# Start of a decoder block on 8 cores: x before c, c spread by TensorE, the norm folded into the turning product, modulation columns on GpSimd

**Profile.** How to read it: one execution, slowest core, us unless ns; L and a number is a source line. 1 busy time by engine, 2 the same in 40 slices (tenths; PEclk the granted TensorE clock), 3 DMA queues, 4 the chain that set the end, 5 groups by cost and what they waited for, 6 DMA issues and landing times. The chain is left out here.

```text
span 408.1 us, 5200 instructions; the slowest of 8 cores (403.0 to 408.1 us)
## 1 busy us (share of the span) xinstructions
PE 358.9 (88%) x1870; PEld 305.3 (75%) x1870; DVE 304.4 (75%) x444; ACT 251.0 (62%) x370; POOL 35.5 (9%) x46
## 2 busy tenths in 40 slices
PE   0463999999999999888969999989959999999993
PEld 0453788899999999566857798778747888887882
DVE  1399889679984998966674334349978999998984
ACT  2655655166563346858896823345838887887762
POOL 0169000000020000100003600000000000000000
PEclk9996899999999999999898999999968999999998
DMA  7999899995789779986000007469957999999941
GB/s 204 328 324 251 265 264 339 308 329 154 257 257 330 228 235 277 331 296 217 1 2 0 2 0 225 188 182 294 336 222 211 306 317 340 343 334 297 338 191 51
DMA packets 26572, 95.64 MB, mean 234 GB/s; under 512 B 2801, under 2 KB 2801, under 8 KB 26546
## 3 DMA queue, kind: packets, MB, share of 16 engines
q1 hardware_dynamic: 26546, 95.31, 72.9%
HBM read 94.77 MB, written 0.52 MB: 234 GB/s over the span
## 5 line engine op out<-in xcount | busy, mean ns | idle before, releaser
L169 ACT ACTIVATE whi<-raw 128x1024 fp32r<-128x1024 f32 (+2 forms) x57 | 58.4, 1036 | 46.1 <-PE ps L193 30.6
L176 DVE TENSOR_TENSOR wlo<-raw,whi 128x1024 fp32r<-128x1024 f32 (+2 forms) x57 | 67.1, 1196 | 11.9 <-ACT whi L169 11.6
L176 DVE TENSOR_TENSOR wlo<-xraw,whi 128x1024 fp32r<-128x1024 f32 x54 | 65.0, 1222 | 7.6 <-ACT whi L169 6.8
L169 ACT ACTIVATE whi<-xraw 128x1024 fp32r<-128x1024 f32 x54 | 56.5, 1058 | 13.9 <-PE ps L193 13.6
L191 PE MATMUL ps<-whi,uhi 128*128 128x296 f32 (+3 forms) x176 | 59.4, 338 | 3.2 <-DVE wlo L176 3.2
L192 PE MATMUL ps<-wlo,uhi 128*128 128x296 f32 (+3 forms) x176 | 58.9, 335 | 0.0
L193 PE MATMUL ps<-whi,ulo 128*128 128x296 f32 (+3 forms) x176 | 58.8, 334 | 0.0
L191 PE MATMUL ps<-uhi,whi 128*128 128x512 f32 (+1 forms) x96 | 35.4, 369 | 7.0 <-DVE ulo L510 7.0
L254 DVE SCALAR_TENSOR_TENSOR ada_raw<-ada_raw,csil 128x1024 f32<-128x1024 f32 x32 | 38.7, 1249 | 0.0
L191 PEld LDWEIGHTS ps<-whi,uhi 128*128 128x128 f32 x176 | 33.1, 188 | 7.2 <-DVE wlo L176 5.2
L191 PE MATMUL ps<-whi,u2hi 128*128 128x512 f32 x88 | 37.1, 422 | 1.0 <-DVE u2lo L1294 1.0
(11 more groups left out here) (262 smaller groups left out, 700.0 us busy)
## 6 DMA issues: line engine op xcount, KB each, us to landing
xraw<-in_panels SPq DMA_DIRECT2D x54, 512.0 KB, 10.5
raw<-in_panels SPq DMA_DIRECT2D x50, 512.0 KB, 8.9
ada_raw<-in_w_ada SPq DMA_DIRECT2D x16, 1024.0 KB, 9.0
gsig<-in_w_ada SPq DMA_DIRECT2D x8, 1024.0 KB, 9.0
arena<-in_x SPq DMA_DIRECT2D x4, 1024.0 KB, 12.8
ada_raw<-in_panels SPq DMA_DIRECT2D x8, 512.0 KB, 9.8
raw<-in_panels SPq DMA_DIRECT2D x4, 384.0 KB, 12.7
raw<-in_panels SPq DMA_DIRECT2D x3, 444.0 KB, 10.9
```

The source lines that it names most:

```text
L169: act.activation(m.whi[:, n % SLOTS, 0:width(n)], raw(m, n), ACT.Copy).then_inc(m.w_hi, 1)
L176: dve.tensor_tensor(m.wlo[:, n % SLOTS, 0:width(n)], raw(m, n), m.whi[:, n % SLOTS, 0:width(n)], ALU.subtract).then_inc(m.w_lo, 1)
```

**Starting point.**

| what | value |
|---|---|
| time, median of 3 | 408.74 us (408.52 to 409.75) |
| profiled execution, slowest core (core 4) | span 408.1 us |
| the eight cores | 403.0 to 408.1 us |
| TensorE, VectorE, ScalarE, GpSimd busy | 88%, 75%, 62%, 9% |
| moved by DMA | 95.64 MB, mean 234 GB/s |
| first product of the keys on TensorE | 36.97 us after the start |

**Task.**

```python
ada = jax.nn.silu(c) @ w_ada[l] + b_ada[l]
sh1, sc1, gt1, sh2, sc2, gt2 = [a[:, None, :] for a in jnp.split(ada, 6, axis=-1)]

u = rmsnorm(h, g_mix[l]) * (1.0 + sc1) + sh1      # h = x, 1024 x 1024
z = u @ w_in[l]                                   # keys, values, latents, queries, gates
...
h = h + gt1 * (y @ w_out[l])                      # after the mixing of both branches
u2 = rmsnorm(h, g_ffn[l]) * (1.0 + sc2) + sh2
...                                               # FFN, then the last rmsnorm
```

**Change tried.** x is loaded first, and of the constants only the identity with it; the rest of the constants comes behind the third `w_ada` pair. The row c, the bias columns and the positions are loaded by ScalarE's queue. c is loaded as one row and spread over the partitions by two TensorE products with ones; sigmoid and product read it from there. VectorE no longer multiplies x by the norm: it scales the identity (128x128) and TensorE multiplies x by that. The sums that make the shift and scale columns go from VectorE to GpSimd, ahead of its angles. The weight panels of the keys are issued behind pairs 0, 2, 4, 6, not 1, 3, 5, 7.

```diff
         @block.sync
-            sp.dma_start(csil[:, :], io.c.partition_broadcast(P)).then_inc(c_landed, 16)
             for i in range(4):
                 sp.dma_start(xs[:, 2 * i:2 * i + 2, :], ...).then_inc(x_landed[i], 16)
                 if i == 0:
-                    sp.dma_start(m.const[:, :], io.const).then_inc(const_landed, 16)
-                    sp.dma_start(m.cols[:, :], io.cols).then_inc(cols_landed, 16)
-                    sp.dma_start(pos_i[:, :], io.positions).then_inc(pos_landed, 16)
+                    sp.dma_start(m.const[:, 0:P], io.const[:, 0:P]).then_inc(ident_landed, 16)
             for n in range(FIRST):
                 ada_load(sp, n)
-                if n % 2:
+                if n % 2 == 0:
                     load_panel(sp, m, P_KM + n // 2)
+                if n == 2:
+                    sp.dma_start(m.const[:, P:NCONST], io.const[:, P:NCONST]).then_inc(const_landed, 16)
...
         @block.gpsimd
+            pool.wait_ge(cols_landed, 16)
+            c = COLS["b_sc1"][0]
+            own.then(pool.tensor_scalar(m.cols[:, c:c + 2 * KT], m.cols[:, c:c + 2 * KT], 1.0, 1.0, ALU.add, ALU.mult))
             for i in range(NC // 2):
...
+            for k in range(KT):
+                pool.wait_ge(ada_done, k + 1)
+                pool.tensor_scalar(aff[:, KT + k:KT + k + 1], m.ada[:, 2 * k:2 * k + 1], col(m, "b_sh1", k), 1.0, ALU.add, ALU.mult).then_inc(aff_ready, 1)
+                pool.tensor_scalar(aff[:, k:k + 1], m.ada[:, 2 * k + 1:2 * k + 2], col(m, "b_sc1", k), col(m, "g_mix", k), ALU.add, ALU.mult).then_inc(aff_ready, 1)
+
+            pool.wait_ge(const_landed, 16)
...
         @block.scalar
-            csig = conv[:, 1, CONV:CONV + D]
-            act.wait_ge(c_landed, 16)
-            act.activation(csig, csil[:, :], ACT.Sigmoid).then_inc(c_sig, 1)
+            act.dma_start(csil[0:1, :], io.c).then_inc(c_landed, 16)
+            act.dma_start(m.cols[:, :], io.cols).then_inc(cols_landed, 16)
+            act.dma_start(pos_i[:, :], io.positions).then_inc(pos_landed, 16)
+            act.wait_ge(c_spread, 1)
+            act.activation(csil[:, :], banks(m, 6, D), ACT.Sigmoid).then_inc(c_sig, 1)
...
         @block.vector
-            dve.tensor_tensor(csil[:, :], csil[:, :], conv[:, 1, CONV:CONV + D], ALU.mult).then_inc(c_sil, 1)
+            dve.tensor_tensor(csil[:, :], csil[:, :], banks(m, 6, D), ALU.mult).then_inc(c_sil, 1)
...
-            def normed(t):
+            def scaled(t):
+
                 dve.wait_ge(rms_ready, t // 2 + 1)
-                dve.tensor_scalar(xs[:, t, :], xs[:, t, :], m.stat[:, NC + t:NC + t + 1], None, ALU.mult).then_inc(x_normed, 1)
+                if t >= 4:
+                    dve.wait_ge(x_turned, t - 3)
+                dve.tensor_scalar(diag[:, t % 4, :], m.ident, m.stat[:, NC + t:NC + t + 1], None, ALU.mult).then_inc(x_normed, 1)
...
             for t in range(4):
-                normed(t)
-            turned(0)
-            normed(4)
-            normed(5)
-            turned(1)
-            turned(2)
-            normed(6)
-            normed(7)
-            turned(3)
+                scaled(t)
+                if t >= 2:
+                    turned(t - 2)
+            for t in range(4, 6):
+                scaled(t)
+                turned(t - 2)
+            scaled(6)
+            scaled(7)
             dve.wait_ge(c_sil, 1)
...
-            affine(0)
+            ada_pair(dve, 0)
             low(P_KM, 1)
-            affine(1)
+            ada_pair(dve, 1)
...
         @block.tensor
-            pe.wait_ge(const_landed, 16)
+            pe.wait_ge(c_landed, 16)
             pe.wait_ge(ready, 4)
+            for half, c in enumerate(HALVES):
+                mm = pe.matmul(banks(m, 6 + half), m.ones[0:1, :], csil[0:1, c], start=True, stop=True)
+            mm.then_inc(c_spread, 1)
...
-                    mm = pe.transpose(banks(m, 2 * (t % 3), D)[:, k * P:(k + 1) * P], xs[:, t, k * P:(k + 1) * P], m.ident)
+                    mm = pe.matmul(banks(m, 2 * (t % 3), D)[:, k * P:(k + 1) * P], xs[:, t, k * P:(k + 1) * P], diag[:, t % 4, :], start=True, stop=True)
```

More of the change, by code:

```diff
@@ L218, in stage_project @@
         xs = kn(m.arena[:, 0:NC * D], NC)
-        cols_landed, const_landed, rows_landed = sem("cols_landed"), sem("const_landed"), sem("rows_landed")
+        cols_landed, ident_landed, const_landed, rows_landed = sem("cols_landed"), sem("ident_landed"), sem("const_landed"), sem("rows_landed")
+        c_spread = sem("c_spread")
+        diag = m.sq[:, :, :].rearrange("p a n -> p (a n)").rearrange("p (a n) -> p a n", n=P)
         pos_landed = sem("pos_landed")
@@ L227, in stage_project @@
         x_turned, u_ready, ulo_ready = sem("x_turned"), sem("u_ready"), sem("ulo_ready")
-        aff_ready, b_ready = sem("aff_ready"), sem("b_ready")
+        aff_ready = sem("aff_ready")
         km_done, km_drained, conv_tap, conv_acc = (sem(n) for n in ("km_done", "km_drained", "conv_tap", "conv_acc"))
@@ L346, in _ @@
                     act.wait_ge(sq_done, t - 1)
-                elif t:
-                    act.wait_ge(c_sil, 1)
                 act.activation(temp[:, t % 2, :], xs[:, t, :], ACT.Square, accum_out=m.stat[:, t:t + 1]).then_inc(sq_done, 1)
@@ L471, in _ @@
             dve.wait_ge(c_sig, 1)
-            dve.tensor_tensor(csil[:, :], csil[:, :], conv[:, 1, CONV:CONV + D], ALU.mult).then_inc(c_sil, 1)
-            dve.wait_ge(cols_landed, 16)
-            c = COLS["b_sc1"][0]
-            dve.tensor_scalar(m.cols[:, c:c + 2 * KT], m.cols[:, c:c + 2 * KT], 1.0, None, ALU.add).then_inc(b_ready, 1)
-            def normed(t):
+            dve.tensor_tensor(csil[:, :], csil[:, :], banks(m, 6, D), ALU.mult).then_inc(c_sil, 1)
+            dve.wait_ge(ident_landed, 16)
+            def scaled(t):
                 dve.wait_ge(rms_ready, t // 2 + 1)
-                dve.tensor_scalar(xs[:, t, :], xs[:, t, :], m.stat[:, NC + t:NC + t + 1], None, ALU.mult).then_inc(x_normed, 1)
+                if t >= 4:
+                    dve.wait_ge(x_turned, t - 3)
+                dve.tensor_scalar(diag[:, t % 4, :], m.ident, m.stat[:, NC + t:NC + t + 1], None, ALU.mult).then_inc(x_normed, 1)
             def turned(t):
@@ L486, in _ @@
             for t in range(4):
-                normed(t)
-            turned(0)
-            normed(4)
-            normed(5)
-            turned(1)
-            turned(2)
-            normed(6)
-            normed(7)
-            turned(3)
-            dve.wait_ge(c_sil, 1)
[L498 to L506, removed]
+                scaled(t)
[6 more added lines that the diff above has]
+            scaled(7)
+            dve.wait_ge(c_sil, 1)
             def u_low(k):
@@ L521, in _ @@
                 if k + 2 < KT:
-                    affine(k + 2)
+                    ada_pair(dve, k + 2)
                 if k in (1, 3, 5):
@@ L548, in _ @@
             dve.wait_ge(ulo_ready, KT)
+            dve.wait_ge(const_landed, 16)
             ada_pair(dve, 8)
@@ L635, in _ @@
             dve.wait_ge(ada_done, NADA)
+            dve.wait_ge(aff_ready, 2 * KT)
             shift, scale = (m.ada[:, 2 * KT:4 * KT].rearrange("p (k s) -> p s k", s=2)[:, n, :] for n in range(2))
```

**After the run.** Change in run time: -1.1%.

The change takes the kernel to 404.73 us (median, 404.25 to 405.93) beside 409.25 us for the kernel before in the same runs: ratio 0.9889, 95% interval 0.9869 to 0.9909, that is 4.5 us faster, between 3.7 and 5.4. The profiled execution has its slowest core at 402.6 us, its cores between 399.1 and 402.6. In some executions of the kernels further down some cores ran at a lower clock throughout; where at most one undisturbed time was left, the kernel is read from undisturbed cores of its trace and has no interval.

What follows compares the result with a forecast made beforehand. The bound was taken as the chain from x to the keys' first product, TensorE being filled from there to 160 us. 6 to 7 us earlier less 1 us gave about 5.5 us gained, 403.2 us, between 400.5 and 406.5.

Steps and rivals of the forecast that it cites:

- x ends near 18 us, 3.8 us earlier: Head of the kernel: x's last quarter, there at 21.77 us before, lands near 18 us; 0.78 MB less gives 2.6 us.
- a better start of the queue: Load queue at the head: perhaps 1 us more gained for x, on top of the bytes' 2.6 us.
- The first panel comes near 23 us and no longer holds ScalarE: Copies of turned x: the panel, seen at 29.11 us, now ahead of pair 1, comes at about 23 us.
- The turning product costs what the transpose did: TensorE turning x: the product with the scaled identity costs the same as the transpose, so no time added.
- The first product comes 6 to 7 us earlier: Start of the keys: split, copies, passes for u and low half give the first product near 30 us.
- From the first product on, what the kernel gains is how much earlier it starts: First product to 160 us: TensorE is filled, so the earlier start is the gain, less what later stages hold back.
- One us is held back later: Keys and gates: GpSimd's angles slow VectorE and gates' loads fill the DMA engines from 160 to 180 us; 1 us taken back.
- the rival's case: Gates: a load-bound stretch takes the whole gain, VectorE slowed in the keys adds 1.5 us, 410.2 us; slower had 0.05.
- The clock: Start of the keys: they may begin at full clock, where before it had fallen to half; none of it counted.

**Why the prediction had the time right and its first product wrong.**

The forecast was 403.2 us, 5.5 us faster than 408.74, as 6 to 7 us at the first product of the keys less 1 us held back later. Measured were 404.73 beside 409.25 us, 4.5 us faster, ratio 0.9889 (0.9869 to 0.9909). The time lies in the forecast range, but partly by luck: the start came only 3.7 us earlier, and the traces, one execution of each kernel, show only 3.2 of the 4.5 us in the projections.

**Main cause.** What is gained up to the end of the projections is gained by the loads. With nothing but the loads changed (x first, 64 KB of identity for 338 KB of constants, 4 KB of c for 512 KB, key panels one pair sooner) the projections ended 3.35 us earlier than before, and with the whole change 3.2 us. With everything changed but the loads they ended 0.55 us later than before. By time the loads alone give two thirds of the gain, ratio 0.9926 against 0.9889; where the rest comes from is open (see below). Of the 3.35 us about 2 come from fewer bytes ahead of x: with the panels left in place the end was at 186.80 us instead of 185.50. The other 1.3 us are those of the panels moved ahead of a pair, by medians of one execution each (0.6 us by means), and the cores of those executions lie 3 to 5 us apart, so this part is not secure.

**x ends near 18 us, 3.8 us earlier.** It did not: the last sum of squares started 2.5 us earlier (22.65 to 20.15, median of the cores). That is the 0.78 MB at 0.3 MB a us which the prediction had worked out as 2.6 us. The added 1 us and more for a better start of the queue was a guess without a row, and it did not come.

**The first panel comes near 23 us and no longer holds ScalarE.** Right: with plain transposes ScalarE took it at 23.10 us in core 2 and had waited 0.2 us for it; in the whole change it was there before ScalarE, held by the turning, could take it (25.46 us).

**The turning product costs what the transpose did.** This step failed. The transpose of f32 is one record of TensorE for 128x128, the product with the scaled identity two, 0.98 against 1.82 us for a tile at full clock. The last ScalarE copy waited for TensorE, and with transposes put back the first product started at 31.05 us, not 33.26. The forecast gave no row for it. The means per record would not have shown it, 273 ns for the transpose and 275 ns for the product; the number of records does, 64 against 128 for the same 64 calls. The Trainium skill, "TensorE: Matmul & The Clock Gate", section "Terms", says that the transpose mode is 4 times faster for FP32; the traces agree that it is faster, but by 1.9 times for a whole tile, and here the measurement decides.

**The first product comes 6 to 7 us earlier.** It came 3.7 us earlier (36.97 to 33.26). The two misses, 1.3 us of x and 2.2 us of turning, are enough to make up the difference of 2.3 to 3.3 us.

**From the first product on, what the kernel gains is how much earlier it starts.** This is the step of the argument that failed most, though the sum hid it. TensorE showed no wait from there to 160 us, so the start looked like the bound. Yet with transposes put back it started 2.2 us earlier and the projections ended no earlier (185.25 against 185.30 us in the same four cores). TensorE then waited 0.9 to 2.6 us ahead of the latents, for VectorE to mask the keys. With the first low half put ahead of the second pair as well, the first product kept its 31 us and the projections ended 4 us later, at 189.60, the kernel no faster than before.

What the end follows is the first product of the latents: the last gate sigmoid came 104.9 to 105.8 us behind it in six of the eight kernels measured, and 106.6 and 107.4 us in the two with the low half ahead. There TensorE had stood 3.2 us in every core, and the granted clock behind that wait was 0.66 to 0.83 from 80 to 90 us in all but one core of each. The latents in turn need both TensorE, done with the keys, and VectorE, done with its pairs and low halves in order up to the masking. Before the change TensorE came last, and VectorE stood 1.8 us (median core) ahead of the masking. In the changed kernel the two are level, so a faster start of TensorE alone is lost.

Two things put VectorE there. The first is when its pairs arrive. Pair 4 can only be asked for when pair 1 is done, and every later load stands behind it in the one queue: in core 2 it was asked for at 34.1 us before, 30.1 in the changed kernel, about 36 with the low half ahead, where the last low half of u then came 4.9 us later. The second is the work moved to GpSimd. The columns were slow to reach ScalarE, and the angles slowed VectorE itself, so that from the last low half to the masking it took 13.7 us and not 11.4 (medians; the wait for the keys themselves left out). That is why the end does not follow pair 4 alone: with the low half ahead and plain transposes it was asked for at 33 us, and with the loads of before put back at 33.9, both earlier than before the change, and both kernels ended the projections later. No run gave the pairs a fourth slot or took only the columns and angles off GpSimd, so the two are not priced apart by an experiment.

**One us is held back later.** Not as it was meant. Up to the end of the projections 0.5 us was held back, 3.7 us at the first product being 3.2 us there. By time nothing was: the slowest core gained 4.5 us. GpSimd's angles do fall on VectorE now, as forecast (a multiplication of pair 8 took 1.76 us in core 2, where it had taken 1.22 us), and TensorE waited 0.3 to 1.4 us for the masked keys in four of the eight cores. The gates' loads, the rival's case, kept a DMA share of 0.96 from 160 to 180 us (mean of eight cores) and took nothing that shows: the end came 105 us behind the latents' start before and after.

**The clock.** Nothing was counted for it, and rightly. The keys again began at half clock, their products of 512 columns starting 0.43 us apart at first and 0.23 us apart after it. The slower pace lasted 3.8 us before and 4.0 us after in the median core, and 3.1 to 6.1 us from core to core in both.

**What stays open.** By the times the whole change is 1.5 us faster than its loads alone (0.9889 against 0.9926; the intervals, 0.9869 to 0.9909 and 0.9899 to 0.9952, just overlap). The traces put no such difference into the projections. It lies behind them, 1.3 us up to the last transposes of the mixing and about 1 us after, where the code is the same. One execution could be scatter, but four of each lie apart: the median core's span was 401.05 to 401.5 us with the whole change and 402.1 to 403.75 with the loads alone. A part of it is TensorE's clock: from 185 to 200 us it was granted 0.89 in three cores of the loads-alone kernel and 1.00 in all cores of the changed one, and these three cores took 29.4 to 29.9 us from the last gate sigmoid to the first of those transposes, the other five 27.7 to 29.1. Why, and whether the work moved between VectorE and GpSimd has to do with it, no run tells. The profiled execution of the kernel before was itself a short one: its median core took 404.00 us, where 18 undisturbed executions of it beside the later kernels gave 404.75 to 406.65. That is why the spans in the traces show 2.9 us of gain and the times 4.5.

**What to carry to other kernels.**

Take bytes out of the way of the first tile, and send small things in one row: 0.78 MB less ahead of x was 2.5 us at x and about 2 us at the end of the stage. Before you shorten one engine's chain, ask which engine the next product waits for. Here a first product 2.2 us earlier was lost because VectorE, with its pairs and low halves in order, was not ready for the product after it, and a change of order that held back one pair cost 5.5 us. A hole in the DMA share is a hint and not a price: closing 5.8 us of idle transfer time (28 to 60 us, with the key panels one pair sooner) moved the end by 0.6 to 1.3 us. Before an operation is replaced by another of the same shape, count the records of each per call, since means per record can agree where the cost is double.

**What the hardware showed that was not expected.**

GpSimd's operations on a single column take 0.26 and 0.34 us when VectorE is idle, and over 2 us while VectorE works without a gap on 128x1024 tiles. GpSimd in core 2 of the changed kernel:

```profile
35.18 2.32 POOL L307 TENSOR_SCALAR aff<-ada,cols 128x1 f32<-128x1 f32 x1 [4.46 <-DVE gsig L256]
37.48 2.40 POOL L308 TENSOR_SCALAR aff<-ada,cols 128x1 f32<-128x1 f32 x1
39.85 0.26 POOL L307 TENSOR_SCALAR aff<-ada,cols 128x1 f32<-128x1 f32 x1
40.09 0.34 POOL L308 TENSOR_SCALAR aff<-ada,cols 128x1 f32<-128x1 f32 x1
```

From 35.09 to 39.74 us VectorE ran without a gap, a low half of u, pair 3 and a panel's low half, and that covers both long ones. The Trainium skill, "GPSIMD Engine Reference", section "Key points", says that GpSimd shares its SBUF interfaces with VectorE and contends with its instructions of two SBUF inputs; the trace agrees, a product of a pair having two such inputs, with a price of 2.0 us an operation. ScalarE waits for these columns. Its largest waits in core 2 from 20 to 70 us, before and after, are (the second holds the waits for the pairs themselves too)

```profile
ACT whi L169 <- DMA raw<-in_panels: 13.5, 4, 5.1
```

```profile
ACT uhi L375 <- POOL aff L308: 15.0, 3, 5.1
```

so what the moved panels took away there, the columns on GpSimd put back. With only the loads changed, so with the columns left on VectorE, these waits of core 2 were 5.3 us for panels and 5.5 us for columns. The end of the projections did not move with it, 185.50 us in that kernel and 185.65 us in the whole change. But VectorE's slack ahead of the masked keys did: 3.65 us there in core 2, none in the whole change.
